# A YOCO trunk on one core: adaLN modulation chunks in another order, eight instead of twelve before the gates, the last four in the second layer

## The edit

The program now counts places, and a table says which chunk stands in each. Places 2 to 9 hold the chunks of layer one and of the shared K/V with two of layer two; places 10 to 13 hold chunks 8 to 11, which are first needed after the attention or at its MLP. Three places lie in the query and key phase, three in the values, two in the gates (two tiles for each gate product instead of four), two in the shared values, and two in the output gates up to head 0. The work of a chunk is the same as before. The last four use other buffers (`ada_raw_up`, `ada_acc_up`) and PSUM banks. The head tables and `in_unit` are not touched.

The diff, cut to its core:

```diff
+CHUNK_AT = {2: 2, 3: 3, 4: 4, 5: 5, 6: 6, 7: 7, 8: 12, 9: 13, 10: 8, 11: 9, 12: 10, 13: 11}
+        ada_raw_up, ada_acc_up = misc[:, 3:5, :], low_tiles[:, 1, :]
+        ada_ps_fv, ada_ps_og, ada_ps_fox = bank[2], bank[4], bank[7]
 # SP: the shared values, queries and output gates
+            fv_pair(0)
+            fv_pair(1)
+            for j in range(2):
+                sp.wait_ge(qk_hi_saved[j], 64)
+            sp.wait_ge(qk_lo_done, 8)
+            ada_loads(10, 0, 4, ada_raw_up)
+            fv_pair(2)
+            ada_loads(10, 4, 8, ada_raw_up)
+            fv_pair(3)
+            ada_loads(11, 0, 4, ada_raw_up)
+            fox_pair(0)
+            ada_loads(11, 4, 8, ada_raw_up)
+            for n in range(1, 8):
+                fox_pair(n)
+            for j in range(2):
+                sp.wait_ge(qk_hi_saved[j], 128)
+            sp.wait_ge(qk_lo_done, 16)
+            ada_loads(12, 0, 8, ada_raw_up)
+            ada_loads(13, 0, 8, ada_raw_up)
 # DVE: queries and keys
             def second_trip():
                 prep(W_QK + 3, 1)
-                for k in range(3, KT):
-                    ada_tile(2, k)
+                ada_tiles(2, 3, 8)
                 rotary(4, 0)
                 prep(W_QK + 4, 0)
-                for k in range(4):
-                    ada_tile(3, k)
+                rotary(4, 2)
                 ada_lane_columns(2)
-                for k in range(4, KT):
-                    ada_tile(3, k)
-                rotary(4, 2)
+            def later_trip(i):
+                prep(i * 2 + (W_QK + 1), 1)
+                ada_tiles(i + 1, 0, 6)
+                rotary(i * 4, 0)
+                prep(i * 2 + (W_QK + 2), 0)
+                ada_tiles(i + 1, 6, 8)
+                rotary(i * 4, 2)
+                ada_lane_columns(i + 1)
 # DVE: values, v_trip(i)
-                for k in range(KT):
-                    ada_tile(i + 6, k)
                 if i < 3:
+                    ada_tiles(5 + i, 0, 8)
                     prep(i * 2 + (W_V + 2), 0)
 # DVE: gates, product q
-                for k in range(4 * (q % 2), 4 * (q % 2) + 2):
-                    ada_tile(chunk, k)
+                ada_tiles(8 + q // 4, q % 4 * 2, q % 4 * 2 + 2)
 ...
-                for k in range(4 * (q % 2) + 2, 4 * (q % 2) + 4):
-                    ada_tile(chunk, k)
 # DVE: shared values
-            for n in range(1, 5):
-                prep(W_FV + n, n % 2)
+            prep(W_FV + 1, 1)
+            ada_tiles(10, 0, 8, *fv_places)
+            prep(W_FV + 2, 0)
+            ada_tiles(11, 0, 4, *fv_places)
+            ada_lane_columns(10, ada_ps_fv)
+            ada_tiles(11, 4, 8, *fv_places)
+            prep(W_FV + 3, 1)
+            prep(W_FV + 4, 0)
 # DVE: output gates
             nc.vector.memset(fv_first[:, :, 64:128], 1.0).then_inc(ones_set, 1)
+            ada_tiles(12, 0, 8, ada_raw_up)
             prep(W_OG + 2, 0)
+            ada_tiles(13, 0, 4, ada_raw_up)
+            ada_lane_columns(12, ada_ps_og)
+            ada_tiles(13, 4, 8, ada_raw_up)
             for t in range(4):
                 row_max(0, t)
 # PE
-            in_body(2, W_QK, A_QK, b=0, half_way=lambda hf, k: ada_sums(3) if (hf, k) == (0, KT - 1) else None)
+            in_body(2, W_QK, A_QK, b=0)
+            ada_sums(3)
+            in_body(3, W_QK, A_QK, b=0)
             ada_sums(4)
-            in_body(3, W_QK, A_QK, b=0)
-            ada_sums(5)
-            with pe.Fori(0, 4) as i:
-                pe.wait_ge(ada_read, i + 6)
-                v_unit(i, W_V, A_V, V_ORDER, lambda: ada_sums(i + 6, ada_ps=ada_ps_v))
-            pe.wait_ge(ada_read, 10)
+            for i in range(4):
+                pe.wait_ge(ada_read, i + 5)
+                v_unit(i, W_V, A_V, V_ORDER, (lambda: ada_sums(i + 5, ada_ps=ada_ps_v)) if i < 3 else None)
 ...
-                            (lambda: ada_sums(9 + q // 2, ada_ps=ada_ps_g)) if q and q % 2 == 0 else None)
+                            (lambda: ada_sums(8, ada_ps=ada_ps_g)) if q == 4 else None)
 ...
-            with pe.Fori(0, 2) as i:
-                v_unit(i, W_FV, A_FV, FV_ORDER, upper_free=(hvar_ready, 8))
+            for i in range(2):
+                if i:
+                    pe.wait_ge(ada_read, 11)
+                v_unit(i, W_FV, A_FV, FV_ORDER, lambda: ada_sums(10 + i, ada_ps=ada_ps_fv), upper_free=(hvar_ready, 8))
+            pe.wait_ge(ada_read, 12)
 ...
+                    if (i, j) == (0, 2):
+                        pe.wait_ge(hvar_ready, 16)
+                        ada_sums(12, ada_ps=ada_ps_og)
+                    if (i, j) == (0, 3):
+                        pe.wait_ge(ada_read, 13)
 ...
+                    if (h, n) == (0, 0):
+                        pe.wait_ge(s_read, 9)
+                        ada_sums(13, ada_ps=ada_ps_fox)
+                    if (h, n) == (0, HF0):
+                        pe.wait_ge(ada_read, 14)
```

More of the change, by code:

```diff
@@ L605, in half_pair, with ada_load, ada_loads @@
                 return w[j * 512:(j + 1) * 512, bass.ds(col, 512)].rearrange("(k p) n -> p k n", p=P)
-            def ada_load(chunk, k, w, col):
-                if isinstance(chunk, int) and chunk == 2 and k < 2:
+            def ada_load(at, k, raw=ada_raw):
+                chunk = CHUNK_AT[at]
+                if (at, k) < (2, 2):
                     sp.wait_ge(columns_full, 4)
                 else:
-                    sp.wait_ge(ada_acc_done, chunk * 8 + (k - 17))
-                sp.dma_start(ada_raw[:, k % 2, :], w[k * P:(k + 1) * P, bass.ds(col, 1024)])\
-                  .then_inc(ada_loaded[k % 2], 16)
+                    sp.wait_ge(ada_acc_done, at * 8 + (k - 17))
+                w = kv_w_ada if chunk >= 12 else w_ada[chunk // 6]
+                col = chunk % 6 * 1024
+                sp.dma_start(raw[:, k % 2, :], w[k * P:(k + 1) * P, col:col + 1024]).then_inc(ada_loaded[k % 2], 16)
+            def ada_loads(at, first, last, raw=ada_raw):
+                for k in range(first, last):
+                    ada_load(at, k, raw)
             def load_slab(g):
@@ L634, in _, with key_pair, value_pair @@
             load_slab(3)
[L636 to L649, removed]
+            def key_pair(p):
+                load_pair(p, p % 2, in_pair(ret_w_in, 256 * p))
+            def value_pair(p):
+                load_pair(p, p % 2, half_pair(ret_w_in, p % 2, 2048 + (p - W_V) // 2 * 512))
             def x_quarter(hf, kh):
                 return x_s[4 * kh:4 * kh + 4, :, half(hf)].rearrange("k p n -> p k n")
-            body(W_V - 2, [half_pair(ret_w_in, j, 2048) for j in range(2)], 5, w_ada[0], 5120)
+            key_pair(2)
+            key_pair(3)
+            ada_loads(2, 0, 4)
+            key_pair(4)
+            ada_loads(2, 4, 8)
+            key_pair(5)
+            key_pair(6)
+            ada_loads(3, 0, 4)
+            key_pair(7)
+            ada_loads(3, 4, 8)
+            value_pair(W_V)
+            ada_loads(4, 0, 4)
+            value_pair(W_V + 1)
+            ada_loads(4, 4, 8)
             for n in range(4):
                 sp.dma_start(x_quarter(n // 2, n % 2), xT[quarter(n // 2, n % 2)]).then_inc(x_moved[n], 16)
-            with sp.Fori(0, 3) as i:
-                body(i * 2 + W_V, [half_pair(ret_w_in, j, i * 512 + 2560) for j in range(2)],
-                     i + 6, w_ada[1], i * 1024)
+            for i in range(3):
+                for j in range(2):
+                    value_pair(W_V + 2 * i + 2 + j)
+                    ada_loads(5 + i, 4 * j, 4 * j + 4)
             def load_gate(q):
@@ L1757, in first_trip @@
                 rotary(0, 0)
-                for k in range(3):
-                    ada_tile(2, k)
+                ada_tiles(2, 0, 3)
                 rotary(0, 2)
@@ L1863, in _ @@
             gate_low(0, 1)
-            ada_lane_columns(9, ada_ps_v)
             gate_low(0, 2)
@@ L1868, in _ @@
             for q in range(NG):
-                chunk = 10 + q // 2
                 if q:
```

97 lines of the change are left out of this document (42 added, 55 removed).

## The program it belongs to

```python
c_act = jax.nn.silu(c)
shift, scale = jnp.split(c_act @ kv_w_ada + kv_b_ada, 2, axis=-1)   # shared K/V
for layer in range(2):
    ada = c_act @ w_ada[layer] + b_ada[layer]                       # 1024 x 6144 weights
    sh1, sc1, g1, sh2, sc2, g2 = jnp.split(ada, 6, axis=-1)
    h = rms_norm(x, gain) * (1 + sc1) + sh1
    x = x + g1 * mixer(h)            # q, k, v, gates = h @ w_in; layer 2: q, output gates
    h = rms_norm(x, gain) * (1 + sc2) + sh2
    x = x + g2 * (jnp.square(jax.nn.relu(h @ w1)) @ w2)
```

## The kernel as it stood

| | |
|---|---|
| median of 3 executions | 2933.5 us (2933.05 to 2935.6) |
| the profiled execution, its own time | 2935.14 us |
| its span from first to last instruction | 2933.6 us |
| mean granted TensorE clock | 0.993 of 2.4 GHz |
| busy, share of the span | PE 98%, VectorE 62%, ScalarE 36%, GpSimd 12% |
| DMA over the span | 149 GB/s |

### One profiled run, no edit

One profiled execution on the slowest core, in us unless ns is written; L12 is line 12 of the kernel. 1 busy time (PEld: TensorE's weight loads), 2 busy tenths in 40 slices (PEclk: granted clock), 3 DMA queues, 4 the chain that ended last, 5 costly groups with the idle time before them and its releaser, 6 DMA issues.

```text
span 2933.6 us, 32929 instructions
## 1 busy us (share of the span) xinstructions
PE 2875.6 (98%) x12724; PEld 2318.9 (79%) x12724; DVE 1829.9 (62%) x2261; ACT 1045.3 (36%) x1341; POOL 337.5 (12%) x486
## 2 busy tenths in 40 slices
PE   6999999999999999999999999999999999999999
PEld 5878888777777888888888787866766888888887
DVE  7676567655557877686855254245454887767673
ACT  5211133322234333333335344334244433333331
POOL 0000000100002000111120010123121100011110
PEclk8999999999999999999999999999999999999999
DMA  7567556753313444654412323455352254475441
GB/s 241 184 225 251 189 172 206 267 189 105 119 37 104 170 143 150 250 202 144 137 43 101 122 87 130 140 130 123 81 118 80 98 172 158 154 260 177 136 137 58
DMA packets 193134, 439.49 MB, mean 150 GB/s; under 512 B 13105, under 2 KB 83172, under 8 KB 192996
## 3 DMA queue, kind: packets, MB, share of 16 engines
q0 software_dynamic: 61616, 222.34, 22.8%
q1 hardware_dynamic: 131380, 215.27, 22.3%
HBM read 314.09 MB, written 123.34 MB: 149 GB/s over the span
## 4 chain that ended last, share of the span: by engine, by line
PE 89%; DVE 5%; ACT 2%; DMA 2%; issue 1%; POOL 0%; SPq 0%; DVEq 0%; ACTq 0%; POOLq 0%
PE ps L2695 8%; PE ps L2697 8%; PE ps L2696 8%; PE ps L2866 6%; PE ps L2868 6%; PE ps L2864 6%; PE ps L2996 4%; PE ps L2492 4%; PE ps L2491 4%; PE ps L2488 4%; PE ps L2621 3%; PE ps L2625 3%; PE ps L2624 3%; PE ps L2448 3%; PE ps L2451 2%; PE ps L2454 2%
## 5 line engine op out<-in xcount | busy, mean ns | idle before, releaser
L2864 PE MATMUL ps<-z_hi,w_hi 128*128 128x512 f32 x768 | 298.8, 389 | 0.0
L2866 PE MATMUL ps<-z_lo,w_hi 128*128 128x512 f32 x768 | 298.8, 389 | 0.0
L2868 PE MATMUL ps<-z_hi,w_lo 128*128 128x512 f32 x768 | 298.8, 389 | 0.0
L2695 PE MATMUL ps<-h_hi,w_hi 128*128 128x512 f32 x576 | 224.4, 390 | 0.0
L2697 PE MATMUL ps<-h_hi,w_lo 128*128 128x512 f32 x576 | 224.1, 389 | 0.0
L2696 PE MATMUL ps<-h_lo,w_hi 128*128 128x512 f32 x576 | 224.1, 389 | 0.0
L2488 PE MATMUL ps<-z_hi,w_hi 128*128 128x512 f32 x512 | 203.5, 397 | 0.0
L2492 PE MATMUL ps<-z_hi,w_lo 128*128 128x512 f32 x512 | 199.4, 389 | 0.0
L2491 PE MATMUL ps<-z_lo,w_hi 128*128 128x512 f32 x512 | 199.2, 389 | 0.0
L1895 DVE SCALAR_TENSOR_TENSOR xT<-ps,ada,xT 128x512 f32<-128x512 f32 x128 | 93.9, 749 | 147.4 <-PE ps L2492 147.4
L1566 DVE TENSOR_TENSOR w_lo<-w_raw,w_hi 128x2048 fp32r<-128x2048 f32 x52 | 118.8, 2285 | 107.4 <-ACT w_hi L1025 107.4
(11 more groups left out here) (398 smaller groups left out, 6635.9 us busy)
## 6 DMA issues: line engine op xcount, KB each, us to landing
t_s<-misc POOLq DMA_DIRECT2D x28, 1792.0 KB, 6.9
misc<-t_s POOLq DMA_DIRECT2D x98, 512.0 KB, 4.2
misc<-w_ada SPq DMA_DIRECT2D x84, 512.0 KB, 4.7
w_raw<-w_mlp_in SPq DMA_DIRECT2D x32, 1024.0 KB, 5.4
w_raw<-ret_w_in SPq DMA_DIRECT2D x24, 1024.0 KB, 7.7
x_s<-xT SPq DMA_DIRECT2D x12, 1024.0 KB, 6.1
xT<-x_s SPq DMA_DIRECT2D x12, 1024.0 KB, 12.3
a_bufs<-w_mlp_out SPq DMA_DIRECT2D x12, 1024.0 KB, 22.5
```

The lines of the kernel that those rows point to most:

```text
L2695: MM(out, hi, b_hi[:, k, :], start=k == 0 and i in (0, 1, 3), stop=False, skip_group_check=True)
L2864: MM(bank[at + m], hi, ring_b(z_hi, slot)[:, cols], start=first and i not in (2, 4, 5), stop=False, skip_group_check=True)
L2866: MM(bank[at + m], hi, ring_b(z_lo, slot)[:, cols], start=False, stop=False, skip_group_check=True)
L2868: mm = MM(bank[at + m], lo, ring_b(z_hi, slot)[:, cols], start=False, stop=last, skip_group_check=True)
```

## Measured

The kernel now needs 1.1% more time.

The changed kernel takes 2965.2 us (median of 5 executions, 2962.8 to 2968.0), the kernel before 2933.5: the ratio is 1.0108, 95% interval 1.0097 to 1.012. That is 31.7 us slower where 19.2 was forecast, inside the stated range by 0.8 us at its upper end; the slowest of the five executions lies above it. The span of the profiled execution is 2966.4 us against 2933.6.

What follows compares the result with a forecast made beforehand. PE, busy 98% of the span, was taken as the bound, through its waits and clock. Terms −8.4 + 10.2 − 2.5 − 4.3 + 1.7 + 22.2 + 0.3 = +19.2 on 2933.5 gave 2952.7 us, range 2941 to 2966.

Steps and rivals of the forecast that it cites:

- a longer wait in the output gates: Contention all through the output gates, 6 in the shared values, nothing won at retention: +36, 2969 us, chance 0.17.
- Queries and keys: Query and key phase: one place fewer, so PE's waits at 150.74 and 188.47 go or shrink, with their clock: −8.4 us.
- start of the values: First value product: PE waits 9.0 us for bias additions now behind the last rotary, plus 2.2 of clock: +10.2 us.
- Gates: Gate products: two tiles instead of four, so the turn is early and two matmuls go: −2.5 us.
- Retention: Retention heads: the wait for `rv_first` and its clock loss go as SP issues fewer tiles beside it: −4.3 us.
- less 0.3 for what else may come last: Retention heads: allowance for any other wait left once the `rv_first` load is early: 0.3 us.
- Shared values: Shared values: waits of about 0.7 at place 10's matmul and about 1 before the second unit: +1.7 us, between 0 and 6.
- the chain of 21.7 us: One chunk's time from first load to transposed sum, taken from four chunks in the values and used for later places: 21.7 us.
- Output gates: Place 12's chunk matmul: PE waits 19.5 us for late loads, plus 2.2 clock and 0.5 for score tiles: +22.2 us.
- The upper bound's reason: Output gates: loads slowed by POOL's head operands and gate spills, a 1 MB load having taken 15.3 us: wait 25.0 us.
- Head 0: At head 0: a hop more, +0.3 us.
- The page's rule: Output gates: skill's fit, 2.0 us fixed plus bytes at 436 GB/s, gives 3.2 us per load, wait 10.0, whole +9.7.

Runs made afterwards that it cites:

- the repair that worked: Changed kernel with the output gates' chunk matmul moved behind score tile 4 on PE, VectorE and SyncE reordered to match: 2937.1 us, ratio 1.0017.
- the version with all repairs: Changed kernel with additions ahead of the last rotary, and later chunk matmuls in shared values and output gates, loads and w_lo reordered: 2917.4 us, ratio 0.9951.

## Looking back

### Why the prediction was right, and where its terms were off

The direction and its cause were right: the gains and losses lie at the places that were named. That the time is inside the range is partly luck. The measured 2965.2 is 12.5 us from the forecast of 2952.7 and under 4 from the rival of "a longer wait in the output gates" (2969, chance 0.17), whose terms are also nearer: a long wait there, more in the shared values, nothing won at retention. Four terms were too low, by 3.9, 7.4, 4.0 and 1.5 us, and two erred the other way by 1.6 and 1.7.

**Queries and keys (−8.4, measured −9.0)** and **start of the values (+10.2, measured +10.7)** are right in mechanism and size. The additions ended at 234.23 in the changed trace, 7.9 us after the eviction that bounds the start otherwise (225.30 + 1.02); the half clock behind cost 2.8 instead of 2.2. In the five other traces with this wait of 8.9 us the stage costs 9.2, 9.3, 9.3, 10.6 and 10.8, so the clock's part was 1.3 to 1.4 in three of them and 2.6 to 2.9 in two.

**Gates (−2.5, measured −4.1).** The term counted PE's idle time at three matmuls. The offset moves by 1.2 us at each: the matmul itself and the start behind it go too.

**Retention (−4.3, measured −0.4).** The load did come earlier: `rv_first` was 7.3 us under way instead of 10.67, and no wait is put down to it. The step that failed is "less 0.3 for what else may come last". ScalarE's chain from the last gate tile to `k_tok` comes last now and PE waits 1.99 us for it; in the kernel before the load hid it. The forecast also took the clock loss as gone. The same wait of 1.99 us has two sequels: windows of 5 us behind it, of the changed kernel and of the run with two loads ahead of pair 43:

```profile
570.00:575.00 5.00, 5.00 (x8) 2.18 (x9) 0.32 (x1) 2.25 (x2) 1.81 (x3) 0.66 0.97 261
```

```profile
568.00:573.00 5.00, 4.46 (x15) 2.52 (x16) 0.86 (x2) 3.39 (x5) 2.36 (x4) 1.00 0.97 272
```

In the first, and in one of the eight runs, the clock fell and the stage gave back all but 0.4 us; in the other seven it stayed and the stage gives 2.1 (six of them with the wait of 1.99, the version without places in the output gates with 0.55 for `rv_first` and 1.73). What decides between them stays open.

**Shared values (+1.7, measured +9.1).** With the offset of −2.6 us taken off, the issue at 1646.72 came at 1649.3, as forecast, and the first tile (1650.8) at 1653.4, where I had 1654.0. The step that failed is the chain of 21.7 us: it took 25.6, and 22.5 to 25.6 in the six traces with this order of loads. The average itself was right. From the first tile to the end of the turn the four chunks of the values took 22.1, 21.0, 21.1 and 22.5 us in the kernel before; the first of them on VectorE:

```profile
244.46 0.75 DVE L1574 TENSOR_SCALAR misc<-misc,c_act 128x1024 f32<-128x1024 f32 x1
245.31 1.28 DVE L1577 SCALAR_TENSOR_TENSOR misc<-misc,c_act 128x1024 f32<-128x1024 f32 x1
...
265.33 1.25 DVE L1586 TRANSPOSE_TENSOR_REDUCE ada_lanes<-misc 128x32 f32<-128x1024 f32 x1
```

VectorE comes to these tiles behind other work and finds two of them in the ring: it waits for neither. In the shared values it waits for nearly every load, 14.6 us in all behind the first tile where it was 10.0 to 11.5 in the values, and two pairs of 1 MB go out between the tiles. The empty ring alone doesn't make the difference: in the experiment with GpSimd's transfers behind place 12 that place starts from an empty ring, too, and takes 21.6 us. Most of the difference is the last tile. From the first tile to the seventh it is 18.4 us against 16.6 to 17.6 in the values, from there to the eighth 4.7 against 1.7 to 2.5. GpSimd's first spill of the values (`fv_s`, 512 KB) goes out just then: in the four traces in which it follows the last tile's load by 0.1 to 1.3 us, that load takes 6.1 to 7.2 us, and in the three in which it follows by 1.8 to 2.1 us, 4.8 to 5.3. No run moved the spill, so this stays a reading. Then the second term, 1 us at `ada_read` 11, was 2.4, because place 11's third and fourth tile were late too (3.85 us of waiting for the fourth). The clock of 0.58 in the 4 us behind the first wait, 1.7 us of loss, stood in this term's upper bound of 6 and not in its size.

**Output gates (+22.2, measured +26.2).** This was the forecast's main term and decided the result: a wait of 23.6 us where I took 19.5 between bounds of 15.8 and 25.0, and 2.6 for the clock instead of 2.2. The upper bound's reason was the right one: beside GpSimd's operands for head 0 and the spills the tiles took up to 12.4 us, and without these the wait was 17.3, near my lower bound of 15.8. But the reason that I gave for the wait as a whole, "the loads of places 12 and 13 stand behind pair 43's on SP", was only half of it. The first issue was forecast to 0.1 us (1856.75 − 4.8 = 1852.0 against 1851.9), and what was mis-sized is the chain behind it, 34.3 us to the end of the turn instead of 30.1. Put ahead of it they were issued only 1 us earlier, the ring being the next limit, and with two tiles landed 5 us earlier the turn came no sooner. What the repair that worked had was not an earlier load but a later matmul.

**Head 0 (+0.3, measured +1.8).** One wait for ScalarE's first exponentials is 2.0 us long instead of 1.3, with the clock behind it. That wait is 2.0 us also in the versions that end up fastest.

**Queries of layer two (0, measured −1.7).** This is the clock and no work of the change: in the trace of the kernel before it is 0.59 from 1766 to 1770 us, in that of the changed kernel 1.00 at the same place (1771 to 1775).

**The page's rule.** By the Trainium skill ("DMA: Bandwidth & Descriptors", "Anatomy of one DMA — SWDGE (gpsimd) path") a transfer of 512 KB would be 3.2 us, an estimate, and the whole +9.7. The fastest tiles in the output gates took 3.6 us, the slowest 12.4. So the fit, which is for one transfer, comes near the fastest and far from those beside GpSimd's loads; the median of the earlier trace rows was nearer and still too low.

**What is shown and what is argued.** Shown by runs: the additions' place; that the waits for the two chunk matmuls in layer two go when they stand later on PE, each time together with a new order on VectorE (and in the output gates on SP); GpSimd's traffic as a part of the long chain; and that the new order of chunks costs nothing that can be measured, since the version with all repairs is as fast as the one without places in the output gates. Read from traces and not tested: that the spill beside the last tile makes the chain of the shared values 25.6 us in one trace and 22.5 in another with the same order. Not shown: what the pair loads between the tiles cost the whole chain.

### What to carry to other kernels

- When background work is moved to another stage, ask for each of its products how long before the consumer asks the first load can start, and put the consumer on the busy engine's program at least a chain's length later. Here moving one small matmul 37 us down PE's order, with VectorE's and SP's orders to match and nothing taken away, took 26 us of loss out of its stage.
- When a chain's length is read in one stage for use in another, add what else is loaded in the new stage, and read it in more than one trace. Here the same chain took 21.0 to 22.5 us in the values, 22.5 to 25.6 in the shared values with one and the same order of loads, and in the output gates 25.9 beside GpSimd's transfers and 21.6 without them.
- Four small operations, 0.69 us together, put behind longer work cost more than ten times their length here (a wait of 8.88 us instead of 0.78): put the small release ahead of the long work when both wait for nearly the same moment.

### What the runs showed of the hardware that was not expected

A load's time depends on what another queue has under way. In the run with two early loads the first tile of 512 KB, issued by SP 2.0 us ahead of GpSimd's first transfer, was there after 4 us. The third, issued 2.9 us behind it, took 15.7 us, while GpSimd's queue moved 3.2 MB in the 22 us from 1852 on. The turn came 1.5 us later than without the early loads: which tile paid for the traffic moved, the sum hardly did.

The half clock of 1.2 GHz after waits of 23.5 to 25.2 us cost no more (2.1 to 3.3 us in five traces, 2.6 in the changed kernel's) than that after one of 8.9 us (1.3 to 2.9 in six, 2.8 in the changed kernel's). After one and the same wait of 1.99 us it came in two traces and stayed away in six.
